# A two-layer attention encoder on eight cores: five hand-written orders of stages in place of one shared list and a planner

### What is the reference?

```python
def layer_ab(x, norm_g, w_in, rel_bias, f_bias, w_out):       # layer 0
    h = rms_norm(x, norm_g)
    proj = h @ w_in       # q_A k_A v_A q_B k_B v_B forget_logits gate
    log_f = jax.nn.log_sigmoid(f_logit + f_bias)
    ya = chunked_relbias_attention(qa, ka, va, rel_bias)      # 8 heads, own 64-row chunk and 8 before it
    yb = forgetting_attention(qb, kb, vb, log_f)              # 8 heads, causal; logits += cumsum(log_f) differences
    y = jnp.concatenate([ya, yb], axis=-1) * jax.nn.silu(gate)
    return x + y @ w_out

def layer_c(x, norm_g, w_in, sinks, w_out):                   # layer 1
    q, k, v, gate = split_cols(rms_norm(x, norm_g) @ w_in, ...)
    y = sliding_window_sink_gqa(rope(q), rope(k), v, sinks)   # 16 heads, window 128
    return x + (y * jax.nn.silu(gate)) @ w_out

out = rms_norm(layer_c(layer_ab(x, ...), ...), norm_f)
```

### What does the change do?

The planner and the shared list go. Five strings, `TENSOR_ORDER`, `SCALAR_ORDER`, `VECTOR_ORDER`, `GPSIMD_ORDER` and `SYNC_ORDER`, give each engine its own order; `stages` reads them. `mic` and `mic1` are split into their parts (scores, values, probs; rows, added, probs, gated; probs, exp), each with its own place. What each part computes stays. Further:

- `pe_scores` waits for the query and key groups of the head pair it uses instead of all of the window, and once more for `s_fd` 5 at the first step (the banks S are also used by `cumulate`).
- The first block of the output projection (16) takes an eighth slot (7) in the room of the B values `VB`, free when the values products of window 2 are done; blocks 17 and 18 take slots 1 and 2. Slot 6 is no longer block 18's.
- The residual is loaded as two DMAs, own tile first, each with a semaphore, right behind block 19; the last norm's weights `GBF` are loaded later, the rotary table at the start.
- `PROJECTED` also covers K groups, and ScalarE waits for it before it writes the normed y. Waits that the shared list had implied are written out (`dve_gated` on its gate group, `dve_gated1` on G1).

```diff
-TAIL_SLOTS = (1, 2, 6, 3, 0) + (4, 5, 1, 2, 4, 3) + (5, 1, 2, 0, 4, 3)
+TAIL_SLOTS = (7, 1, 2, 3, 0) + (4, 5, 1, 2, 4, 3) + (5, 1, 2, 0, 4, 3)
...
+TENSOR_ORDER = """
+K.0.0:a roots K.0.0:b K.0.1:a K.0.1:b K.0.2:a cumulate K.0.2:b K.0.3:a K.0.3:b G.0.0:a scores.0.0 G.0.0:b
...
+VECTOR_ORDER = """
+K.0.0 logs cumulate scan K.0.1 K.0.2 K.0.3 rows.0.0 G.0.0 rows.0.1 probs.0.0 G.0.1 rows.0.2 added.0.0 probs.0.1
...
+def stages(order):
+    items = []
+    for word in order.split():
+        what, *rest = word.split(".")
+        if what in GROUP_KINDS:
+            name, _, half = word.partition(":")
+            items.append(("group", GROUP[name], "ab".index(half) if half else 1))
...
+PROJECTED = 1 + max(gr.g for gr in GROUPS if gr.what in ("Q", "G", "K"))
...
-        w_at = [r_w + 32768, r_w, r_w + 16384, r_ht + 24576, r_k, r_k + 16384, r_l1]
+        w_at = [r_w + 32768, r_w, r_w + 16384, r_ht + 24576, r_k, r_k + 16384, r_l1, r_vb]
...
-            if s == 0:
-                pe.wait_ge(s_j, last_group("Q", w) + 1)
-                pe.wait_ge(s_j, last_group("K", w) + 1)
+            if s == 0 or h // 2 > step_rows(w, s - 1)[0] // 2:
+                for what, pair in (("Q", h // 2), ("K", h // 2 * 2 + 1)):
+                    pe.wait_ge(s_j, 1 + max(gr.g for gr in GROUPS if (gr.what, gr.n, gr.i) == (what, w, pair)))
+            if (w, s) == (0, 0):
+                pe.wait_ge(s_fd, 5)
...
-                for item in ITEMS:
+                for item in stages(TENSOR_ORDER):
                     what = item[0]
                     if what == "group":
                         pe_group(item[1], item[2])
-                    elif what == "mic":
-                        w, k = item[1:]
-                        if k < STEPS:
-                            pe_scores(w, k)
-                        if k >= 2:
-                            pe_values(w, k - 2)
-                        if 1 <= k <= STEPS:
-                            pe_probs(w, k - 1)
+                    elif what == "scores":
+                        pe_scores(*item[1:])
+                    elif what == "values":
+                        pe_values(*item[1:])
+                    elif what == "probs":
+                        pe_probs(*item[1:])
...
+                    if what == "residual":
+                        sp.wait_ge(s_proj, PROJECTED)
+                        for i in (1, 0):
+                            sp.dma_start(X1[:, i, :], x_rows[P * (T0 + i):P * (T0 + i) + P, :]).then_inc(s_xr[i], 16)
+                        sp.dma_start(WM[:], c_window).then_inc(s_tables, 16)
```

More of the change, by code:

```diff
@@ new lines, with group_of @@
+"""
+SYNC_ORDER = """
+load.3 load.4 sums load.5 step.0.1 step.0.3 load.6 load.7 scored.1 load.8 step.1.0 load.10 step.1.2 load.9
+load.11 load.12 scored.2 load.13 load.14 step.2.1 step.2.3 scored.3 load.15 load.16 load.17 load.18 step.3.0
+load.19 residual load.20 load.21 load.22 load.23 load.24 load.25 table load.26 load.28 load.27 load.29 load.30
+load.32 load.31 last
+"""
+GROUP_KINDS = ("V", "Q", "K", "G", "O", "KV", "Q1", "G1", "O1")
+def group_of(word):
+    what, n, i, *ks = word.split(".")
+    return what, int(n), int(i), tuple(int(k) for k in ks[0]) if ks else tuple(range(NK))
@@ L1097, in dve_gated @@
             y = YT[:, i, col:col + HD]
+            if i not in [step_rows(w, n)[1] for n in range(s)]:
+                dve.wait_ge(s_j, 1 + max(gr.g for gr in GROUPS if (gr.what, gr.n, gr.i) == ("G", w, i)))
             dve.wait_ge(s_rinv, st + 1)
@@ L1662, in _ @@
                         sp_cum(0, 1)
-                    elif what == "mic":
+                    elif what == "step":
                         w, k = item[1:]
```

387 lines of the change are left out of this document (165 added, 222 removed).

### What does the profiler show before the change?

One profiled execution on the slowest core, in us unless ns is written; L12 is line 12 of the kernel. 1 busy time (PEld: TensorE's weight loads), 2 busy tenths in 40 slices (PEclk: granted clock), 3 DMA queues, 4 the chain that ended last, 5 costly groups with the idle time before them and its releaser, 6 DMA issues.

```text
span 446.6 us, 7234 instructions; the slowest of 8 cores (432.3 to 446.6 us)
## 1 busy us (share of the span) xinstructions
PE 393.6 (88%) x2654; PEld 365.7 (82%) x2654; DVE 269.8 (60%) x687; ACT 241.6 (54%) x468; POOL 164.2 (37%) x132
## 2 busy tenths in 40 slices
PE   7879799699989999979999998996969696878893
PEld 5779678599979999978899997995848596878772
DVE  3977558377754356653336775456755564587874
ACT  4475772664544374352347445437632758667743
POOL 0004526440027186012407001534670286456460
PEclk9999999989999999998999999997989988889898
DMA  7999201711042230052042104447920567642001
GB/s 195 325 326 302 98 1 68 212 53 49 0 124 102 95 113 21 0 189 95 0 141 96 50 1 120 122 107 154 296 75 1 200 212 248 207 170 85 11 1 47
DMA packets 16403, 52.63 MB, mean 118 GB/s; under 512 B 1888, under 2 KB 3936, under 8 KB 16368
## 3 DMA queue, kind: packets, MB, share of 16 engines
q1 hardware_dynamic: 16224, 52.14, 36.8%
q10 hardware_dynamic: 144, 0.03, 0.1%
HBM read 51.61 MB, written 0.56 MB: 117 GB/s over the span
## 4 chain that ended last, share of the span: by engine, by line
PE 58%; DVE 14%; ACT 11%; DMA 9%; issue 4%; SPq 2%; DVEq 0%; ACTq 0%
PE J L707 40%; PE T L959 6%; PE PV L1028 4%; PE S L1007 4%; DMA X<-in_x_rows 4%; DMA XN<-in_x_rows 3%; DMA BIAS_B<-cum_forget 2%; ACT QD L754 1%; PE PV L1247 1%; PE PV L1040 1%; ACT XN L860 1%; DVE QD L807 1%; ACT W L623 1%; SPq L618 1%; SPq L1610 1%
## 5 line engine op out<-in xcount | busy, mean ns | idle before, releaser
L628 POOL TENSOR_TENSOR W<-WRAW,W 128x1024 fp32r<-128x1024 f32 x45 | 108.7, 2433 | 160.5 <-ACT W L623 159.8
L707 PE MATMUL J<-W,hT 128*128 128x256 f32 x912 | 127.7, 296 | 1.3 <-DVE KX L796 1.3
L707 PEld LDWEIGHTS J<-W,hT 128*128 128x128 f32 x912 | 119.4, 201 | 1.8 <-DVE KX L796 1.5
L707 PE MATMUL J<-hT,W 128*128 128x512 f32 (+2 forms) x576 | 102.8, 337 | 2.4 <-DVE QD L807 2.4
L707 PEld LDWEIGHTS J<-hT,W 128*128 128x128 f32 x576 | 91.2, 192 | 10.2 <-DVE QD L807 2.8
L964 ACT ACTIVATE PT<-T 128x512 fp32r<-128x512 f32 (+1 forms) x72 | 33.8, 511 | 67.5 <-PE T L959 67.4
L623 ACT ACTIVATE W<-WRAW 128x1024 fp32r<-128x1024 f32 x48 | 49.1, 1048 | 0.4 <-DMA WRAW<-in_w_in 0.2
L968 DVE TENSOR_TENSOR PT<-T,PT 128x512 fp32r<-128x512 f32 (+1 forms) x72 | 39.2, 581 | 8.0 <-ACT PT L964 7.7
L959 PE MATMUL T<-identR,L 128*128 128x128 f32 x232 | 34.6, 286 | 6.5 <-DVE yT L968 4.3
L748 ACT ACTIVATE KX<-J 64x512 fp32r<-64x512 f32 (+1 forms) x32 | 16.8, 526 | 43.1 <-DVE J L792 42.9
L707 PE MATMUL J<-WR,yT 128*128 128x512 f32 x144 | 38.6, 414 | 0.3 <-DVE yT L968 0.3
(11 more groups left out here) (160 smaller groups left out, 544.8 us busy)
## 6 DMA issues: line engine op xcount, KB each, us to landing
WRAW<-in_w_in SPq DMA_DIRECT2D x48, 512.0 KB, 5.0
WRRAW<-in_w_out SPq DMA_DIRECT2D x16, 512.0 KB, 5.4
xt<-in_xt SPq DMA_DIRECT2D x8, 512.0 KB, 12.0
XN<-in_x_rows SPq DMA_DIRECT2D x8, 512.0 KB, 13.9
BIAS_B<-cum_forget SPq DMA_DIRECT2D x8, 512.0 KB, 4.8
HK<-in_ext_bias SPq DMA_DIRECT2D x8, 192.0 KB, 3.6
WVFRAW<-in_w_first SPq DMA_DIRECT2D x4, 264.0 KB, 8.1
X<-in_x_rows SPq DMA_DIRECT2D x1, 1024.0 KB, 17.8
```

Of the source, the lines that this page charges most:

```text
L628: eng.tensor_tensor(parts[LO], raw, parts[HI].bitcast(F32), ALU.subtract)\
L707: mm = nc.tensor.matmul(bank_of(gr)[:, 0:width(gr)], lhsT, rhs, start=(m == 0), stop=(m == per - 1))
```

### What were the times without the change?

| | us |
|---|---|
| median of 3 runs | 444.94 |
| lowest, highest | 442.86, 447.72 |
| the profiled execution | 448.43 |
| its span, slowest core (4) | 446.6 |
| spans of the other cores | 432.3 to 445.8 |

### What was expected?

TensorE, busy 393.6 of 446.6 us, bounds the kernel through idle time and low clock. Terms of 25.9 us less 3.0 of added waits gave 448.4 - 25.9 + 3.0 = 425.5, or 422 against the median; range 411 to 440.5.

### Did it help?

The kernel now needs 6.5% less time.

| | before | after |
|---|---|---|
| median of the runs, same chip | 446.33 (442.86 to 450.03, 4 runs) | 417.72 (414.81 to 418.23, 4 runs) |
| the profiled execution | 448.43 | 418.16 |
| its span, slowest core | 446.6 (core 4) | 416.4 (core 6) |
| spans of the other cores | 432.3 to 445.8 | 409.1 to 413.7 |

The changed kernel takes 0.935 of the time, interval 0.9308 to 0.9392. The forecast was 422.0. In some executions the cores of one die run slower at a lower clock; the ratios in this document leave those out, the medians in us do not.

A forecast was written before the change was run, and what follows sets the result against it.

The forecast's parts named there:

- A: Forget chain, up to the first transposes: VectorE runs copy, scan and sum through earlier; 4.0 us gained, between 0 and 5.0.
- D: Layer 1 up to its first scores: most of the 3.6 us transposes' wait goes; 2.5 us gained, between -2 and 11.1.
- E: Layer 1's pairs and last projection: waits for the pairs' low parts shrink; 3.0 us gained, between 0 and 8.4.
- added waits: New waits where fixed orders put roundings that need a DMA ahead of ScalarE's emptyings; 3.0 us lost, between 0 and 8.
- B: Ends of windows 0 to 2: folds no longer wait for the sum ysum; 5.5 us gained, between 0 and 7.6.
- C: Window 3 and output projection: waits for the residual and at the window's start go; 10.9 us gained, between 4.3 and 16.9.
- 6 us of waits: Window 3 and output projection: waits, mainly on VectorE, put against 39.1 us of TensorE work, making 45 us.
- the 42 that was given as its sign: Layer 1's pairs: from the first scores to TensorE's last matmul, 42 us expected.
- near 30: Whole kernel: the summed gain if all 13 us of lost clock time followed the idle time.
- Rival 1: Layer 1 gives the gain back through block loads and ScalarE's roundings; median 433 us (429 to 440), chance 0.22.
- Rival 3: Slower: ScalarE stands at roundings of late blocks ahead of layer 1's first KV group and first pair; 453 us, chance 0.08.

The follow-up runs named there:

- a_chain_back: The changed kernel with VectorE's forget chain (logs, copy, scan) put back at its place of before; 422.17 us, 0.9396 of the kernel before.
- b_sums_late: The changed kernel with VectorE's last sums of windows 0 and 2 put behind key groups of the next window; 424.02 us, 0.9437 of the kernel before.
- x_early_in_before: The kernel before with only the residual's one DMA issued right behind block 18; 446.03 us, 0.9897 of the kernel before.
- g_gate_late: The changed kernel with only VectorE's gating of pair 2 moved behind pair 5's rotation, sums alternating between two tiles; 410.88 us, 0.9233 of the kernel before.
- after_again: The changed kernel itself, unchanged, run again; 418.25 us, 0.9309 of the kernel before.

### Why the prediction came out as it did

The total, 422.0 against 417.72, is near by luck, because errors of opposite sign lie in it: A to D gave 12.6 us more than I took, E 8.3 less, and the 3.0 for added waits did not show ahead of layer 1. Profiled against profiled it was 425.5 against 418.16, 7.3 us too few; the medians lie nearer because the kernel before measured 446.33 this time and not 444.94.

**A, right on the mark, less in the mean.** The scan started at 67.30 (forecast near 67), the first minimum at 80.89 (82), the transposes at 84.88 (86). The scan itself was taken as 3.31 and took 2.28, which I had not seen coming: GpSimd was in its way before. Of the 4.3 on the slowest cores 1.2 is an earlier start. What the chain's place itself gave is about 2.5: a_chain_back shows 4.5, of which 2.0 are its own later and longer scan.

**B, undersized.** The folds' waits went, as the term said. But I counted idle time and 1.4 us of clock. Adding up, in stretches of 2 us, TensorE's busy time times one less the granted clock gives 3.2 us of clock lost in this stage before and 0.0 after; idle time went from 6.2 to 0.0. The remaining 1.2 of the 10.5 is TensorE work at full clock that the stage no longer holds (203.8 before, 202.6 after), as some of it moved across the stage's marks. b_sums_late shows the exchange: 3.9 us idle, 5.9 lost. The well over a hundred moved parts that I feared brought no wait at all.

**C, mechanism right, size off.** The residual's wait went (worth 4.6 by x_early_in_before), the waits at the window's start went, and against my 6 us of waits that would come late next the trace has 2.3 us of idle time and no clock lost. The term lies at its upper bound, 16.8 of 16.9, only because 2.3 us of work left the stage for D, which the term did not count; without it C is 14.5. The first KV group came at 326.6, not near 340. I had bounded VectorE's waits from its busy share; with work placed between each dependence it had time to follow although it is busy 28.7 of 39.1 us. The residual landed 14.1 us after issue, not within 12 (the sum in the term gave 7.5 to 9.5), and 1.2 us ahead of its first use it did no harm.

**D, right in size, by other shares.** The 3.6 for the transposes became 0.9, a wait of 1.7 went; the wait for `KX` in front of the first scores grew from 1.8 to 3.6, the serial VectorE chain that the text named. The stage also runs at 1.00 instead of 0.86, and it does 1.7 us more work. Idle time and clock together fell from 11.1 to 5.5, so the term was 5.6 less those 1.7. The first scores came at 359.2, not near 375, since the stages ahead were shorter.

**E, wrong in sign.** The step that failed is the sum of that term: it took 3.0 us from "The new order sends two pairs' scores ahead and puts half groups between" and set no wait against them that the new order brings. The gain itself was real: the values products' three waits of 3.7 for `PT` are gone, transposes wait 0.7 for it in their place on the cores where no gating of pair 5 was held, and once the gating of pair 2 is out of GpSimd's way (g_gate_late) the stage takes 42.0 us, the 42 that was given as its sign. What it did not price is a meeting that the new order creates: a 0.27 us instruction that takes 2.48 us, on the path of `QZ`, with half clock behind the wait that follows. In the kernel before no gating took more than 0.93 us on any core. The meeting took back the gain of the stage: 3 to 4 us on cores 0 to 4, held against the 41.7 to 42.6 of g_gate_late. The 5.3 of loss on core 6 has two more parts, the second meeting (the wait of 2.2) and a lower clock, told below. The price was at hand in term C, where the Trainium skill, SBUF — State Buffer, "Who interferes with whom", was weighed for block 18's low parts; I applied the rule to low parts on VectorE only and not to VectorE's short instructions. In the stages that the change moved the runs agree with the rule: the VectorE instructions that were held have two SBUF operands (the scan, the gating, the low parts), and those beside them with a PSUM operand (`ysum<-PV`, `L<-S,WM`, two of `QZ<-T`) kept their times of 0.40, 0.47 and 0.86 while GpSimd ran. For the low parts themselves, six of eight took 1217 to 1227 ns on VectorE on core 6 of the changed kernel and the others 1646 and 1785; on core 4 of the kernel before four of eight took 2162 to 2548, the longest of them in the earlier trace rows.

Two SBUF operands are not the only ones that are held, though. Near 33 us, in a part that the change leaves alone, both kernels have on all eight cores a VectorE instruction of 128x2 elements with one SBUF operand and two constants, and it takes 2.37 us beside GpSimd's low parts, where the same line and shape takes 0.17 at 41.43 us, with GpSimd idle. VectorE and GpSimd on core 6 of the changed kernel:

```profile
33.30 2.37 DVE L916 TENSOR_SCALAR var<-ss 128x2 f32<-128x2 f32 x1
```

```profile
33.23 4.77 POOL L591 TENSOR_TENSOR W<-WRAW,W 128x1024 fp32r<-128x1024 f32 x2 [31.88 <-ACT W L586]
```

**The clock.** The prediction let the clock out of the sum and gave "near 30" for the case that all of it followed the idle time. Profiled against profiled the gain is 448.43 - 418.16 = 30.3. In B, C and D the loss by clock went from 11.7 us to nothing, together with the idle time, so what the Trainium skill, TensorE: Matmul & The Clock Gate, "What's actually happening", states, that the throttled state is the default and activity releases it, was the better guide there than my sum. In E it went the other way: on core 6 from 3.3 to 8.1, behind the two waits of 3.6 and 3.3, and with the granted clock near 0.8 from 392 us to the last matmul on cores 6 and 7 alone, where the other cores have 1.00. Core 7, then core 0:

```profile
393.00:409.00 16.00, 12.64 (x58) 9.97 (x57) 11.33 (x32) 5.67 (x12) 4.82 (x2) 0.81 0.00 0
```

```profile
393.00:404.00 11.00, 10.36 (x56) 8.03 (x54) 8.29 (x22) 4.08 (x8) 4.62 (x2) 1.00 0.00 0
```

Core 7 has the same waits as core 0 and needs 48.2 us for the stage against 45.5, so about 2.6 us are this clock and not the order. The repeat (after_again) shows stretches at 0.81 on all eight cores, but at other places: on core 0 both 275 to 289 and 345 to 358 us, and none from its first scores on. The kernel before and g_gate_late have none. What sets it is not explained by any run.

**The rivals.** Rival 1 had the place right (layer 1 gives something back) and the cause wrong: ScalarE's roundings and loads were in time; its waits for a block's landing sum to 1.9 us on core 6 in the whole kernel. Rival 3's wait did not occur.

### What carries over to other kernels?

When an order is written anew, look at VectorE and GpSimd, whose low parts here held VectorE's instructions, for what will stand beside what, short instructions too, and above all the ones on which a queue hangs: a move of 0.2 us decides between 0.27 and 2.4. Mending one meeting shifts the next, so read all cores of the trace, since a core that missed the meeting is the experiment's control. Price an idle pocket of TensorE with the clock behind it where the stretch shows one below 1.00 (3.9 us idle cost 5.9), and do not expect an order in numbers (`lo.27.0` ahead of `lo.26.1`) to help while a semaphore counts in the old one.
